# Turning the normed tiles of two blocks inside down projections, and moving a sequence's last output tiles

## The chip, the cores and the metric

One Trainium2 chip. The program runs on all 8 cores, each on its own 2 of the 16 sequences, with no exchange between cores. The metric is the device time of the slowest core, in microseconds (us), median of the runs. About 0.2% (5.1 us) is what a measurement of this kernel can tell from no change.

## What is computed

One layer: a half-step SwiGLU feed-forward, a mixer (a Fourier group beside grouped-query attention), a second half-step feed-forward, and a final norm. Cut to what matters here:

```python
x = x + 0.5 * swiglu(rms_norm(x, ffn1_norm), ffn1_w_gate, ffn1_w_up, ffn1_w_down)
h = rms_norm(x, mix_norm)
u = h @ w_in
...
x = x + jnp.concatenate([f_out, a_out], axis=-1) @ w_out
x = x + 0.5 * swiglu(rms_norm(x, ffn2_norm), ffn2_w_gate, ffn2_w_up, ffn2_w_down)
y = rms_norm(x, final_norm)
```

with `swiglu(h) = (silu(h @ w_gate) * (h @ w_up)) @ w_down`. A sequence has 2048 positions, the model 1024 channels, the feed-forward 2752 inner features. x is float32; matmul inputs are bfloat16.

## The kernel before, in words

A sequence is 16 tiles T of 128 positions, in 4 blocks of 4 tiles (block b holds T = 4b to 4b+3; the third block is b = 2, the fourth b = 3). The inner features are cut into 6 groups: group 0 is short (one chunk of 128 and a half chunk of 64), groups 1 to 5 have four chunks of 128. x stays in SBUF as tiles `xs`; weights, the products and other short-lived data share `arena`.

For each group and block the work is a **gate_up** (per chunk 8 matmuls for the gate, line 1202, or 1196 for the half chunk, and 8 for up, line 1206; ScalarE takes silu of the gate from PSUM, line 1310; VectorE multiplies it with up, line 1516, or 1513 for the half chunk) and a **down** (per tile two halves of 512 columns, line 1228, each with one matmul per chunk; VectorE adds each half from PSUM to x, line 1530, the *addition* below). The products of a block go to one of two buffers by turns, so a gate_up may run ahead of the down of the block before. Gate and up use PSUM banks 0 to 3. The halves of a down take the four banks 4 to 7 in a ring, and so do the transposes described next: each taker waits until the bank's last content was read.

Before the first group a tile must be normed and turned. ScalarE squares and sums a tile (`sq`, line 1285), GpSimd makes the reciprocal root for four tiles (`rs`, lines 975 and 978), VectorE writes the normed tile to one of four `hbuf` buffers (`h`, line 1492), and the tile is turned so that channels lie on partitions, in `hm` (`tr`). In the first feed-forward of the first sequence TensorE turns it with 8 transposes (line 1033) into one bank of the ring, and the bank is copied to `hm` by ScalarE for even T (line 1292) or VectorE for odd T (line 1466). Everywhere else nearly all tiles are turned by a DMA on SyncE's queue (line 810), and TensorE has no part in it.

All engines run in program order over one list of tags that `Schedule.build` writes: each engine's program walks the list and issues its own part of each tag, with semaphores between. So the place of a tag in the list sets its place in every queue at once. `gate_up(..., per=...)` puts tags behind each chunk, `down(..., between)` behind each tile, `turn_block` gives four ring banks and puts four `tr`, and `norm_tiles` spreads the four norm steps of a block over the chunks of a gate_up.

At the **seam** the second feed-forward of sequence 0 and the first of sequence 1 are woven together, so that TensorE has work while tiles are normed. The finished tiles of sequence 0 get their final norm there (tag `y`): ScalarE scales the tile (line 1355), GpSimd multiplies it with the gain (line 984), SyncE stores it (line 874). `gain n "m"` loads the gain of the mixer's norm into the buffer that the last `y` reads, and waits for that `y`.

Of the kernel before, what the change touches and what calls it, by code (L numbers as in the profile page):

```python
# [192 lines left out]
class Schedule:  # L193
# [64 lines left out]
    def down(self, s, which, gi, tb, between=((), (), (), ())):  # L258

        for tt in range(4):  # L260
            for dh in range(2):
                self.give(("dn", s, which, gi, 4 * tb + tt, dh))
            self.put("dn", s, which, gi, 4 * tb + tt)
            for tag in between[tt]:
                self.put(*tag)

    def middle_groups(self, s, which, first):
# [140 lines left out]
    def build(self):  # L408
# [28 lines left out]
        self.gate_up(0, 1, 1, 0, chunks=(2, 3))  # L437
        self.down(0, 1, 0, 1)
        self.down(0, 1, 1, 0)
        self.gate_up(0, 1, 1, 1, [(0, 1, 2)])  # L440
        self.put("ld", 0, 1, 2)
        self.turn_block(0, 1, 2)
        for b in (2, 3):
            self.gate_up(0, 1, 0, b)
            self.down(0, 1, 1, b - 1)
            self.gate_up(0, 1, 1, b, [(0, 1, b + 1)] if b < 3 else ())
            if b < 3:
                self.turn_block(0, 1, b + 1)
            self.down(0, 1, 0, b)
        for s in range(NSEQ):  # L450

            prev = self.middle_groups(s, 1, (1, 3))
# [15 lines left out]
            q = lambda *Ts: self.squares(s, "m", *Ts)  # L468
# [5 lines left out]
            for j, (b, c) in enumerate(order):  # L474
# [5 lines left out]
                if c:  # L480
                    T = 4 * b + c - 1
# [65 lines left out]
            n = s + 1  # L547
            q = lambda a, *Ts: self.squares(n if a == 1 else s, a, *Ts)
            t = lambda a, *Ts: self.tiles(n if a == 1 else s, a, *Ts)
# [20 lines left out]
            self.down(n, 1, 0, 1, [[], q("f", 12), [], q("f", 13)])  # L570
            self.gate_up(n, 1, 0, 2, per=(q("f", 14), q("f", 15)))
            self.down(n, 1, 1, 1, [q(1, k) for k in range(12, 16)])
            self.gate_up(n, 1, 1, 2, per=[t(1, 12), t(1, 13), t(1, 14), t(1, 15)])
            self.down(n, 1, 0, 2, [t("f", k) for k in range(12, 16)])
            self.down(n, 1, 1, 2)
            self.put("ld", n, 1, 2)
            self.put("gain", n, "m")
            self.gate_up(n, 1, 0, 3)
            self.gate_up(n, 1, 1, 3)
            self.down(n, 1, 0, 3)  # L580
        return self

# [1059 lines left out]
def _lows(down):  # L1642
    return np.ascontiguousarray(np.stack([_rows(down[GROUPS[g][0][0]:GROUPS[g][0][0] + 512]) for g in range(1, NG)]))


def _short(gate, up, down):
    wide = _rows(np.concatenate([gate[:, 0:128], up[:, 0:128]], axis=1))
    half = _rows(np.concatenate([gate[:, 2688:2752], up[:, 2688:2752]], axis=1))
    low = np.concatenate([np.zeros((64, D), np.float32), down[2688:2752]], axis=0)
    return np.ascontiguousarray(np.concatenate([wide, half, down[0:128], low], axis=1))  # L1650
# [47 lines left out]
```

## Time and profile before

| what | us |
|---|---|
| median of 3 runs | 2553.07 |
| lowest and highest run | 2551.28, 2553.17 |
| the profiled execution, its own time | 2551.16 |
| its span on the slowest core (core 4) | 2549.6 |
| spans of the eight cores | 2543.0 to 2549.6 |
| TensorE (PE) busy, of that span | 2496.3 (98%) |
| VectorE (DVE), ScalarE (ACT), GpSimd (POOL) busy | 1180.8, 941.5, 226.2 |

The span reaches from a core's first to its last instruction; the time of the execution has 1.6 us around it. PE's busy time counts a matmul from start to modelled end, and the ends overlap the next matmul, so PE at 98% isn't PE at its best rate: where its clock is low it is busy too. The clock that was granted to PE stands in a column of its own (1.00 is 2.4 GHz, 0.50 is 1.2 GHz, what lies between is a mean over the stretch).

### The profile page before, as it was taken

The numbers are of one execution on the slowest core, as the hardware profiler recorded it, in microseconds if no ns is written. First come the engines' busy times: TensorE is split into PE (matmuls) and PEld (weight loads), VectorE is DVE, ScalarE is ACT, GpSimd is POOL, SyncE is SP. The second block draws the span as 40 slices with busy tenths as digits, with TensorE's granted clock in tenths as the row PEclk, the third lists the DMA queues.
The fourth block names the chain that finished last, engine by engine and source line by source line (L and its number), as shares of the span: only waits on it lengthen the run. The fifth ranks groups of instructions, "written<-read, shape, count | busy, mean of one in ns | idle before, by whom it ended". The sixth has DMA issues, their size and how long they took to land.

```text
span 2549.6 us, 43079 instructions; the slowest of 8 cores (2543.0 to 2549.6 us)
## 1 busy us (share of the span) xinstructions
PE 2496.3 (98%) x15422; PEld 1214.9 (48%) x15422; DVE 1180.8 (46%) x1786; ACT 941.5 (37%) x1268; POOL 226.2 (9%) x274
## 2 busy tenths in 40 slices
PE   8999999999999999999999999999999999999997
PEld 3444444456665444444444444444566644444443
DVE  4544443675334533333555433347553454344436
ACT  3311111479998111111342111126899951111113
POOL 2000000150000100000232000004200010000001
PEclk9999999999999999999999999999999999999999
DMA  9321333443212703312556320244232133202303
GB/s 224 53 54 21 50 50 63 116 108 76 76 22 45 141 1 50 50 29 43 133 142 139 68 50 2 49 124 101 66 76 76 35 64 63 34 17 50 50 1 132
DMA packets 129229, 174.92 MB, mean 69 GB/s; under 512 B 97152, under 2 KB 97536, under 8 KB 125184
## 3 DMA queue, kind: packets, MB, share of 16 engines
q0 software_dynamic: 17520, 79.83, 19.1%
q1 hardware_dynamic: 111504, 92.33, 12.8%
q8 instruction: 131, 2.15, 0.4%
q14 instruction: 74, 0.61, 0.1%
HBM read 197.69 MB, written 29.36 MB: 89 GB/s over the span
## 4 chain that ended last, share of the span: by engine, by line
PE 94%; DVE 2%; issue 2%; DMA 1%; ACT 1%; POOL 0%; DVEq 0%; SPq 0%; POOLq 0%; ACTq 0%
PE pp L1228 23%; PE pp L1206 23%; PE pp L1202 23%; PE pp L1046 9%; PE pp L1061 5%; PE pp L1141 4%; PE pp L1074 2%; PE pp L1242 2%; PE pp L1196 1%; DMA arena<-ffn_chunks 1%; PE pp L1106 1%; PE pp L1117 1%; DVE xs L1530 0%; ACT arena L1362 0%; PE pp L1258 0%
## 5 line engine op out<-in xcount | busy, mean ns | idle before, releaser
L1310 ACT ACTIVATE arena<-pp 128x512 f32<-128x512 f32 x352 | 209.9, 596 | 1451.2 <-PE pp L1202 1409.7
L1202 PE MATMUL pp<-hm,arena 128*128 128x512 bf16 x2672 | 633.0, 380 | 5.5 <-DVE hm L1466 2.8
L1516 DVE TENSOR_TENSOR arena<-pp,arena 128x512 bf16<-128x512 f32 x336 | 232.3, 692 | 874.0 <-PE pp L1206 872.3
L1206 PE MATMUL pp<-hm,arena 128*128 128x512 bf16 x2688 | 636.3, 380 | 0.0
L1228 PE MATMUL pp<-arena 128*128 128x512 bf16 x2688 | 614.2, 380 | 9.6 <-DVE xs L1530 9.2
L1530 DVE SCALAR_TENSOR_TENSOR xs<-pp,xs 128x512 f32<-128x512 f32 x768 | 503.1, 687 | 111.4 <-PE pp L1228 71.7
L1362 ACT ACTIVATE arena<-pp 128x1024 bf16<-128x1024 f32 x512 | 495.0, 1021 | 25.1 <-PE pp L1046 11.9
L1228 PEld LDWEIGHTS pp<-arena 128*128 128x128 bf16 x2688 | 262.6, 98 | 350.3 <-issue 44.1
L1202 PEld LDWEIGHTS pp<-hm,arena 128*128 128x128 bf16 x2672 | 260.9, 98 | 322.9 <-issue 10.3
L1206 PEld LDWEIGHTS pp<-hm,arena 128*128 128x128 bf16 x2688 | 263.1, 98 | 318.0 <-issue 2.2
L1046 PE MATMUL pp<-arena 128*128 128x512 bf16 x1024 | 304.1, 379 | 1.9 <-ACT arena L1362 0.7
L1061 PEld LDWEIGHTS pp<-arena 128*128 128x128 bf16 x4096 | 189.3, 97 | 116.1 <-issue 3.7
L1061 PE MATMUL pp<-arena 128*128 128x65 bf16 x4096 | 203.2, 193 | 2.5 <-issue 2.0
L1141 PE MATMUL pp<-xs,arena 128*128 128x512 bf16 x512 | 154.3, 379 | 0.8 <-DVE arena L1445 0.8
L915 POOL DMA_DIRECT2D arena<-ffn_chunks x80 | 43.1, 559 | 1079.9 <-PE pp L1228 1079.8
L1285 ACT ACTIVATE junk<-xs 128x1024 bf16<-128x1024 f32 x104 | 109.6, 1054 | 62.0 <-DVE xs L1530 30.8
L1492 DVE SCALAR_TENSOR_TENSOR hbuf<-xs,rstd,gbuf 128x1024 bf16<-128x1024 f32 x96 | 123.2, 1304 | 18.8 <-DMA gbuf<-ffn_norm 9.9
L1046 PEld LDWEIGHTS pp<-arena 128*128 128x128 bf16 x1024 | 94.9, 97 | 75.5 <-issue 42.2
L1454 DVE TENSOR_TENSOR xs<-pp,xs 128x512 f32<-128x512 f32 x64 | 44.1, 691 | 137.2 <-PE pp L1141 136.4
L975 POOL TENSOR_SCALAR svar<-ssq 128x4 f32<-128x4 f32 (+1 forms) x38 | 8.9, 235 | 884.6 <-ACT junk L1285 488.6
L1242 PE MATMUL pp<-hm,arena 128*128 128x512 bf16 x320 | 75.6, 379 | 1.4 <-DVE xs L1553 1.4
L1074 PE MATMUL pp<-hm,xs 128*128 128x512 bf16 x256 | 72.6, 379 | 0.0
(105 smaller groups left out, 1031.8 us busy)
## 6 DMA issues: line engine op xcount, KB each, us to landing
arena<-ffn_chunks POOLq DMA_DIRECT2D x80, 512.0 KB, 12.6
arena<-ffn_down POOLq DMA_DIRECT2D x20, 1024.0 KB, 21.2
y<-xs SPq DMA_DIRECT2D x32, 512.0 KB, 2.7
xs<-x SPq DMA_DIRECT2D x28, 512.0 KB, 8.6
park<-xs SPq DMA_DIRECT2D x24, 512.0 KB, 4.3
xs<-park SPq DMA_DIRECT2D x24, 512.0 KB, 10.7
xs<-rope SPq DMA_DIRECT2D x8, 512.0 KB, 5.5
xs<-csmat SPq DMA_DIRECT2D x4, 1024.0 KB, 11.3
```

What stands on the lines that cost most here:

```text
L1046: ins = pe.matmul(bank(bk), lhsT=kT[h][:, kc * 128:(kc + 1) * 128], rhs=qT[:, c, qb * 512:qb * 512 + 512], start=True, stop=True)
L1061: ins = pe.matmul(accum(h)[:, j, 0:65], lhsT=PT[n % 4][:, q:q + 128], rhs=Vt[:, kc, h, 0:65], start=(kc == 0 and j == 0), stop=(kc == 15 a ...
L1074: ins = pe.matmul(bank(b), lhsT=win_f(s)[:, k, g * 128:(g + 1) * 128], rhs=hm[:, k, blk * 512:blk * 512 + 512], start=(k == 0), stop=(k == 7))
L1141: ins = pe.matmul(bank(b), lhsT=lhs, rhs=wout(s)[:, k, dh * 512:(dh + 1) * 512], start=(k == 0), stop=(k == 7))
L1202: ins = pe.matmul(bank(q), lhsT=wg(ci, d), rhs=rhs(d), start=(d == 0), stop=(d == 7))
L1206: ins = pe.matmul(bank(q + 1), lhsT=wu(ci, d), rhs=rhs(d), start=(d == 0), stop=(d == 7))
L1228: ins = pe.matmul(bank(b), lhsT=lhs, rhs=wd[:, ci, dh * 512:(dh + 1) * 512], start=(ci == 0), stop=(ci == n_c - 1))
L1242: ins = pe.matmul(bank(q), lhsT=lhs, rhs=hm[:, d, b * 512:b * 512 + 512], start=(d == 0), stop=(d == 7))
L1310: act.activation(out=out, in_=bank(k % 2 * 2, 64 if half else 128), func=AF.Silu).then_inc(*tick("silu", tag[1:]))
L1362: act.activation(out=PT[n % 4], in_=pp[n % 2][:, :], func=AF.Exp, scale=0.125).then_inc(*tick("exp", (s, n)))
L1516: dve.tensor_tensor(out=actb[o % 2][:, ci, :], in0=bank(k % 2 * 2 + 1), in1=silub[k % 2], op=ALU.mult) \
L1530: dve.scalar_tensor_tensor(out=x, in0=bank(bank_of[("dn", s, which, gi, T, dh)]), scalar=0.5, in1=x, op0=ALU.mult, op1=ALU.add).then_inc(* ...
```

## The change

In sequence 0, the transposes of the third and fourth block no longer stand together after a gate_up (32 in a row, while the fourth normed tile is still being made), but one to two tiles at a time behind the tiles of a down projection: `h` of T+3 and `tr` of T behind the first tile, `tr` of T+1 and T+2 behind the second, `tr` of T+3 behind the third. For the third block this is the down of group 1, block 1; for the fourth that of group 1, block 2. The order of the blocks moves with them: the down of group 1 now follows its own gate_up (with the short down of group 0, block 2, between them in the second case), where the gate_up of group 0 of the next block stood between. The short down of group 0, block 2 leaves its place behind the fourth block's turning. Since `down` now has `tr` tags of TensorE among those put between its tiles, it gives them a bank of the ring.

At the seam, tiles 12 to 15 of sequence 1 are normed behind the first, second and third chunk (two, one, one) in place of one behind each of the four. The `y` of tiles 12 to 15 of sequence 0 go from behind the tiles of the short down of block 2 to behind the chunks of the gate_up of group 1, block 3; the `gain` load follows them, and the weight loads of group 2 (`ld`) now stand ahead of the `y` on GpSimd's queue.

```diff
--- before.py
+++ after.py
@@ -262,6 +262,8 @@
                 self.give(("dn", s, which, gi, 4 * tb + tt, dh))
             self.put("dn", s, which, gi, 4 * tb + tt)
             for tag in between[tt]:
+                if tag[0] == "tr" and tag[1:3] == (0, 1):
+                    self.give(("T",) + tag[1:])
                 self.put(*tag)
 
     def middle_groups(self, s, which, first):
@@ -437,16 +439,20 @@
         self.gate_up(0, 1, 1, 0, chunks=(2, 3))
         self.down(0, 1, 0, 1)
         self.down(0, 1, 1, 0)
-        self.gate_up(0, 1, 1, 1, [(0, 1, 2)])
-        self.put("ld", 0, 1, 2)
-        self.turn_block(0, 1, 2)
-        for b in (2, 3):
-            self.gate_up(0, 1, 0, b)
-            self.down(0, 1, 1, b - 1)
-            self.gate_up(0, 1, 1, b, [(0, 1, b + 1)] if b < 3 else ())
-            if b < 3:
-                self.turn_block(0, 1, b + 1)
-            self.down(0, 1, 0, b)
+        q = lambda *Ts: self.squares(0, 1, *Ts)
+        h = lambda *Ts: [("h", 0, 1, T) for T in Ts]
+        tr = lambda T: [("tr", 0, 1, T)]
+        for b in (1, 2):
+            T = 4 * b + 4
+            self.gate_up(0, 1, 1, b, per=(q(T, T + 1), q(T + 2, T + 3), h(T, T + 1), h(T + 2)))
+            if b == 1:
+                self.put("ld", 0, 1, 2)
+            else:
+                self.down(0, 1, 0, 2)
+            self.down(0, 1, 1, b, [h(T + 3) + tr(T), tr(T + 1) + tr(T + 2), tr(T + 3), []])
+            self.gate_up(0, 1, 0, b + 1)
+        self.gate_up(0, 1, 1, 3)
+        self.down(0, 1, 0, 3)
         for s in range(NSEQ):
 
             prev = self.middle_groups(s, 1, (1, 3))
@@ -570,13 +576,13 @@
             self.down(n, 1, 0, 1, [[], q("f", 12), [], q("f", 13)])
             self.gate_up(n, 1, 0, 2, per=(q("f", 14), q("f", 15)))
             self.down(n, 1, 1, 1, [q(1, k) for k in range(12, 16)])
-            self.gate_up(n, 1, 1, 2, per=[t(1, 12), t(1, 13), t(1, 14), t(1, 15)])
-            self.down(n, 1, 0, 2, [t("f", k) for k in range(12, 16)])
+            self.gate_up(n, 1, 1, 2, per=[t(1, 12, 13), t(1, 14), t(1, 15), ()])
+            self.down(n, 1, 0, 2)
             self.down(n, 1, 1, 2)
             self.put("ld", n, 1, 2)
+            self.gate_up(n, 1, 0, 3)
+            self.gate_up(n, 1, 1, 3, per=[t("f", k) for k in range(12, 16)])
             self.put("gain", n, "m")
-            self.gate_up(n, 1, 0, 3)
-            self.gate_up(n, 1, 1, 3)
             self.down(n, 1, 0, 3)
         return self
```

Line numbers of the changed kernel are higher by 6 in the engine programs: 1202 becomes 1208, 1228 becomes 1234, 1033 becomes 1039, 1530 becomes 1536, 1492 becomes 1498, 1466 becomes 1472, 1516 becomes 1522.

**PE, third block of sequence 0.** Before: the fourth chunk of gate_up of group 1, block 1, the 32 transposes, the short gate_up of block 2, and the down of group 1, block 1.

```order
L1202 MATMUL pp<-hm,arena 128x512 x8
L1206 MATMUL pp<-hm,arena 128x512 x8
L1033 MATMUL pp<-mats_sb,hbuf 128x128 x32
L1202 MATMUL pp<-hm,arena 128x512 x8
L1206 MATMUL pp<-hm,arena 128x512 x8
L1196 MATMUL pp<-hm,arena 128x512 x8
L1228 MATMUL pp<-arena 128x512 x32
```

And the same place of the changed kernel:

```order
L1208 MATMUL pp<-hm,arena 128x512 x8
L1212 MATMUL pp<-hm,arena 128x512 x8
L1234 MATMUL pp<-arena 128x512 x8
L1039 MATMUL pp<-mats_sb,hbuf 128x128 x8
L1234 MATMUL pp<-arena 128x512 x8
L1039 MATMUL pp<-mats_sb,hbuf 128x128 x16
L1234 MATMUL pp<-arena 128x512 x8
L1039 MATMUL pp<-mats_sb,hbuf 128x128 x8
L1234 MATMUL pp<-arena 128x512 x8
L1208 MATMUL pp<-hm,arena 128x512 x8
```

The transposes are the same 32; each group of them now has a tile of the down (8 matmuls) ahead of it, and the last has one behind it before the short gate_up needs the turned tiles.

**DVE, the fourth block of sequence 0**, changed kernel, from the third chunk's product of gate_up of group 1, block 2 to the first product of the next gate_up (before, the four `hbuf` rows, the two copies and the additions stood apart, in that order):

```order
L1498 SCALAR_TENSOR_TENSOR hbuf<-xs,rstd,gbuf 128x1024 x2
L1522 TENSOR_TENSOR arena<-pp,arena 128x512
L1498 SCALAR_TENSOR_TENSOR hbuf<-xs,rstd,gbuf 128x1024
L1536 SCALAR_TENSOR_TENSOR xs<-pp,xs 128x512 x10
L1498 SCALAR_TENSOR_TENSOR hbuf<-xs,rstd,gbuf 128x1024
L1536 SCALAR_TENSOR_TENSOR xs<-pp,xs 128x512 x2
L1472 COPY hm<-pp 128x8x128
L1536 SCALAR_TENSOR_TENSOR xs<-pp,xs 128x512 x2
L1472 COPY hm<-pp 128x8x128
L1536 SCALAR_TENSOR_TENSOR xs<-pp,xs 128x512 x2
L1522 TENSOR_TENSOR arena<-pp,arena 128x512
```

One normed tile stands ahead of the eight additions of the short down (and the first two of the next), the other behind them, and each copy behind the additions of a tile.

**DVE at the seam.** Before: the gate_up of group 1, block 2 of sequence 1, with one normed tile behind each of the four products, and then the additions of two downs.

```order
L1516 TENSOR_TENSOR arena<-pp,arena 128x512
L1492 SCALAR_TENSOR_TENSOR hbuf<-xs,rstd,gbuf 128x1024
L1516 TENSOR_TENSOR arena<-pp,arena 128x512
L1492 SCALAR_TENSOR_TENSOR hbuf<-xs,rstd,gbuf 128x1024
L1516 TENSOR_TENSOR arena<-pp,arena 128x512
L1492 SCALAR_TENSOR_TENSOR hbuf<-xs,rstd,gbuf 128x1024
L1516 TENSOR_TENSOR arena<-pp,arena 128x512
L1492 SCALAR_TENSOR_TENSOR hbuf<-xs,rstd,gbuf 128x1024
L1530 SCALAR_TENSOR_TENSOR xs<-pp,xs 128x512 x16
```

And now:

```order
L1522 TENSOR_TENSOR arena<-pp,arena 128x512
L1498 SCALAR_TENSOR_TENSOR hbuf<-xs,rstd,gbuf 128x1024 x2
L1522 TENSOR_TENSOR arena<-pp,arena 128x512
L1498 SCALAR_TENSOR_TENSOR hbuf<-xs,rstd,gbuf 128x1024
L1522 TENSOR_TENSOR arena<-pp,arena 128x512
L1498 SCALAR_TENSOR_TENSOR hbuf<-xs,rstd,gbuf 128x1024
L1522 TENSOR_TENSOR arena<-pp,arena 128x512
L1536 SCALAR_TENSOR_TENSOR xs<-pp,xs 128x512 x16
```

Between the fourth product and the first addition nothing is left on VectorE.

## Rows read from the trace of the kernel before

**Rows 1.** The page's head and its first part: busy us, share, instructions of each engine.

```profile
span 2549.6 us, 43079 instructions; the slowest of 8 cores (2543.0 to 2549.6 us)
...
PE 2496.3 (98%) x15422; PEld 1214.9 (48%) x15422; DVE 1180.8 (46%) x1786; ACT 941.5 (37%) x1268; POOL 226.2 (9%) x274
```

**Rows 2.** The waits of PE over the whole span: us in total, times, longest.

```profile
PE pp L1033 <- DVE hbuf L1492: 7.6, 8, 1.5
```

**Rows 3.** Timeline of PE, third block: start, length, instruction, [idle before, releaser].

```profile
79.69 1.06 PE L1033 MATMUL pp<-mats_sb,hbuf 128*128 128x128 bf16 x16
...
82.16 0.61 PE L1033 MATMUL pp<-mats_sb,hbuf 128*128 128x128 bf16 x8 [1.42 <-DVE hbuf L1492]
...
85.10 3.57 PE L1202 MATMUL pp<-hm,arena 128*128 128x512 bf16 x8 [1.14 <-DVE hm L1466]
...
93.10 7.07 PE L1228 MATMUL pp<-arena 128*128 128x512 bf16 x32
```

**Rows 4.** Timeline of PE, fourth block.

```profile
113.82 1.06 PE L1033 MATMUL pp<-mats_sb,hbuf 128*128 128x128 bf16 x16
...
117.94 0.84 PE L1228 MATMUL pp<-arena 128*128 128x512 bf16 x2
...
123.08 0.61 PE L1189 MATMUL pp<-xs 128*128 128x128 bf16 x8
```

**Rows 5.** Timeline of DVE, third block.

```profile
80.02 0.69 DVE L1516 TENSOR_TENSOR arena<-pp,arena 128x512 bf16<-128x512 f32 x1 [0.38 <-PE pp L1206]
...
80.63 2.47 DVE L1492 SCALAR_TENSOR_TENSOR hbuf<-xs,rstd,gbuf 128x1024 bf16<-128x1024 f32 x2
...
83.02 0.68 DVE L1466 COPY hm<-pp 128x1024 bf16<-128x1024 bf16 x1
```

**Rows 6.** Timeline of DVE, the additions of one short down projection.

```profile
55.63 4.87 DVE L1530 SCALAR_TENSOR_TENSOR xs<-pp,xs 128x512 f32<-128x512 f32 x8
```

**Rows 7.** Timeline of PE, earlier places with the same kinds of work.

```profile
27.29 0.59 PE L1228 MATMUL pp<-arena,acth 128*128 128x512 bf16 x2 [1.30 <-DVE acth L1513]
...
39.44 1.95 PE L1033 MATMUL pp<-mats_sb,hbuf 128*128 128x128 bf16 x32
...
54.64 0.59 PE L1228 MATMUL pp<-arena 128*128 128x512 bf16 x2
...
58.97 7.07 PE L1228 MATMUL pp<-arena 128*128 128x512 bf16 x32
```

**Rows 8.** Timeline of ACT: one copy of a turned tile.

```profile
80.39 1.02 ACT L1292 ACTIVATE hm<-pp 128x1024 bf16<-128x1024 bf16 x1 [1.52 <-PE pp L1033]
```

**Rows 9.** Windows, core 4: length, busy of PE to POOL, PEclk, DMA, GB/s.

```profile
25.00:31.00 6.00, 4.68 (x20) 1.46 (x19) 3.84 (x7) 3.32 (x6) 0.00 (x0) 1.00 1.05 313
```

**Rows 10.** Timeline of PE at the seam.

```profile
1365.20 0.59 PE L1228 MATMUL pp<-arena 128*128 128x512 bf16 x2
...
1369.76 0.38 PE L1228 MATMUL pp<-arena 128*128 128x512 bf16 x1 [2.67 <-DVE xs L1530]
...
1372.61 7.89 PE L1228 MATMUL pp<-arena 128*128 128x512 bf16 x32
```

**Rows 11.** Timeline of DVE at the seam.

```profile
1362.70 1.28 DVE L1492 SCALAR_TENSOR_TENSOR hbuf<-xs,rstd,gbuf 128x1024 bf16<-128x1024 f32 x1
...
1366.15 2.86 DVE L1492 SCALAR_TENSOR_TENSOR hbuf<-xs,rstd,gbuf 128x1024 bf16<-128x1024 f32 x1
...
1368.93 4.86 DVE L1530 SCALAR_TENSOR_TENSOR xs<-pp,xs 128x512 f32<-128x512 f32 x8
```

**Rows 12.** Timeline of POOL at the seam.

```profile
1365.57 10.28 POOL L984 TENSOR_TENSOR xs<-xs,gbuf 128x1024 f32<-128x1024 f32 x4 [12.42 <-ACT xs L1355]
```

**Rows 13.** The cores: span and mean granted clock of core 1.

```profile
core 1: 2547.7 us, clock 0.996
```

**Rows 14.** Windows of 80 to 94 us, core 1 above, core 4 below.

```profile
80.00:94.00 14.00, 10.85 (x67) 5.37 (x65) 6.01 (x8) 3.23 (x4) 0.00 (x0) 0.88 1.06 156
...
80.00:94.00 14.00, 10.85 (x59) 4.94 (x57) 5.06 (x6) 3.23 (x4) 0.00 (x0) 0.76 1.05 166
```

## Prediction

> **What bounds the kernel now.** I read the page first: TensorE is busy for 98% of the span [rows 1], so a change that adds or removes no matmul can only win TensorE's idle time, or time in which its clock is low. The waits of TensorE come next: 7.6 us are waits of the transposes for VectorE's normed tiles [rows 2]. Then the timelines of TensorE and VectorE where the diff cuts, and the granted clock by stretches. I work on core 4, the slowest, and come to the others at the end.
>
> *Third block.* The transposes start at 79.69, when only two of four normed tiles are ready. TensorE waits 1.42 us for the third, a little for the fourth, 1.14 for the last copy, and then runs the first gate matmuls of the short gate_up in 3.57 us for eight [rows 3]. In eight at the full rate there are 1.73 (7.07 for 32, less the 0.17 of the last one's tail, is 6.90) [rows 3]. So the clock has fallen to 1.2 GHz behind the gaps; the granted clock of 80 to 94 is 0.76 [rows 14]. From 79.69 to the down at 93.10 are 13.41 us [rows 3]. Needed are 32 transposes, which took 1.95 with a tail of 0.2 where nothing held them [rows 7], so 1.73, and three groups of eight, 5.18: 6.91. **Lost: 6.5**, of it 2.8 by the clock (85.10 to 93.10 is 8.00 for 5.18) and 3.7 idle.
>
> *Fourth block.* From 113.82 over the transposes and the short down to 123.08 are 9.26 us, for 1.73 + 3.45 (16 matmuls) = 5.18 [rows 4]. **Lost: 4.1**, of it 1.7 by the clock: 117.94 to 123.08 is 5.14 for 3.45.
>
> *Seam.* VectorE comes to the fourth normed tile only behind the fourth product, and it takes 2.86 us there, against 1.28 for the one before, while GpSimd multiplies four output tiles with the gain [rows 11, 12]. The additions start at 1368.93, and TensorE, out of banks, waits 2.67 us [rows 10, 11]. The short down takes 1365.20 to 1372.61, 7.41 us, and the down behind it 7.89 instead of 7.07, again a low clock [rows 3, 10].
>
> **The change, part by part.** The matmuls, transposes, copies, norms and additions are the same in number. What changes is what stands beside them.
>
> *Third block, inside the down of block 1.* I lay VectorE's queue against TensorE's, with 79.69 as the start of the down. VectorE: product 80.02 to 80.71, third normed tile to 81.83 (two in 2.47, each 1.2 behind the other), two additions at a pace of 0.61 (eight in 4.87) to 83.1, fourth normed tile to 84.3, two additions to 85.5, copy (0.68) to 86.1 [rows 5, 6]. TensorE: tile one needs the last product only for its seventh matmul, at 80.99, so it runs through to 81.42; 8 transposes 0.43; tile two needs the bank of the first addition (82.5) at 82.72: no wait; 16 transposes to 84.45; tile three needs the bank of tile two's first half, whose addition ends at 84.9: **0.6 us idle**; then the banks are free in time, ScalarE's copies (1.02 each) too [rows 8]. The down ends at 88.97, and the last copy, behind the additions of tile three at 87.8, ends near 88.5. So no wait before the short gate_up. Bounds: 0.2, if each VectorE step is a little shorter; 2.0, if the last copy misses the end by what one addition and one copy take. I take 0.6. Gain 6.5 - 0.6 = **5.9**.
>
> *Fourth block.* Here the short down, 16 matmuls in 3.45 us, is bound by VectorE already: its eight additions take 4.87 [rows 6], and where nothing precedes them it takes 4.33 (54.64 to 58.97) [rows 7]. Now the third normed tile stands ahead of them. From the end of the gate_up: product to 1.0, normed tile to 2.2, additions ending at 2.8, 3.5 and so on by 0.61. TensorE does two tiles by 1.73 and waits to 3.0 (1.25 us), then 0.18 for each of the next three halves; the short down ends at 5.24, not 3.45: 1.8 idle. In the down behind it the first tile ends at 7.15, tile two at 9.3, and tile three waits 0.35 behind the fourth normed tile: the whole ends at 14.4, where 3.45 + 1.73 + 6.90 = 12.1 are work. New loss **2.3**, gain 4.1 - 2.3 = **1.8**. Bounds 1.5 and 3.5, the latter with the 1.2 us of another normed tile on the path.
>
> *Does the clock hold in these gaps?* The nearest place is the first short down, where TensorE waited 1.30 us and then ran at VectorE's pace [rows 7]: the granted clock of 25 to 31 is 1.00 with 1.3 us of non-busy time [rows 9]. It is almost the pattern that I expect for the fourth block, so I count nothing for the clock. The pattern before, gap on gap between bare transposes, is the one that goes.
> The Trainium skill, page "TensorE: Matmul & The Clock Gate", section "A second HAM failure mode: psum-queue depth-cycling", speaks against this: micro-idles between matmul groups that cycle through PSUM banks make the clock oscillate. The row above does not show it for short gaps; by that rule both new downs would run partly at the low level, and it is the rival of the clock below.
>
> *Seam.* The four normed tiles now stand behind the first three products, where VectorE sits idle, and no output tile is multiplied beside them; the squares' root was ready before the first one anyway. The first addition can follow the fourth product at once, and the short down should take the 4.33 of its like [rows 7]: 7.41 - 4.33 = 3.1. Without the long gap the next down keeps its clock: 7.89 - 7.07 = 0.8. Gain **3.9**; bounds 2.7 (a core that had no low clock there) and 4.1.
>
> *What is moved past what.* The output tiles (four of GpSimd in 10.28 us, 2.6 each [rows 12]) go behind chunks that take 3.45 each, so they fit; ScalarE's part lies between two silus. SyncE's stores and the gain load come some 20 us later, and behind them stand only loads for the mixer and the stores before it, hundreds of us off. The weight load of group 2 on GpSimd now runs ahead of the multiplies, so it is earlier. VectorE's product isn't slowed: the eight additions beside the multiplies took 4.86 as ever [rows 11]. Zero for all of these.
>
> *Sum on core 4:* 5.9 + 1.8 + 3.9 = 11.6, span 2549.6 to 2538.0. But 5.3 of it is clock (2.8 + 1.7 + 0.8), and other cores had less of that to lose. Core 1 ends at 2547.7 [rows 13] with a granted clock of 0.88 in 80 to 94 where core 4 has 0.76 [rows 14], half the loss; with half of the 5.3 everywhere it wins 8.9 and ends at 2538.8. The quickest core of before (2543.0 [rows 1]) wins its idle time only, some 6, and ends at 2537. So the slowest core is another, near 2539, and the gain in the span 10.8. The profiled execution took 2551.16 against a median of 2553.07. From the first this gives 2540.4, from the second 2542.3; the slower runs probably hold more low clock at these places, part of which goes too. I say **2541.5**.
>
> **The rivals.**
> (a) *The clock falls once in the new downs* (the short down of block 2 is the place). For: on core 4 the low clock followed 2.0 us of gaps in the fourth block. Against: rows 9. Price: as in the third block, 2.8: **2544.3**.
> (b) *VectorE can't follow*, in both turned downs it becomes the bound, each copy comes late and the short gate_up waits: the 7.7 of the two blocks shrinks to nothing and the seam alone is left: 2553.07 - 3.9 = **2549.2**. Against: VectorE's work in the third block's down (two norms, eight additions, two copies: 2.4 + 4.9 + 1.3 = 8.6 us) just equals TensorE's 8.63; for: there is no slack in that.
> (c) *The seam does not do what it says*: the normed tiles or the moved multiplies only shift the wait to the next gate_up. Then 2541.5 + 3.9 = **2545.4**.
> (d) *Slower*: the bank pacing holds both turned downs at 1.2 GHz for their whole length. Each has 8.63 us of work, so 17.3 are added to the 2.9 idle, against 10.6 removed and 3.9 at the seam: 2553.07 + 5.7 = **2558.8**. It decides from 23 us at half clock on (11.6 lost); the longest low stretch that I saw is some 6 us long.
>
> **How the numbers follow.** Forecast 0.67, (a) 0.16, (c) 0.06, (b) 0.08, (d) 0.03. The forecast's own bounds: with the idle at its least (0.2 and 1.5) and the whole 11.6 on the slowest core, 2538; with it at its most (2.0, 3.5) and the seam at 2.7, 2545.3. The range takes in (a) and (c) and leaves out (b) and (d) and some tail: **2537.5 to 2547.5**. About 0.2%, 5.1 us, is what can be told from no change, so faster means below 2548: 0.88 (forecast, (a), (c), and none of (b)); same 0.09; slower 0.03.
>
> **What would show it.** Right: no wait over 0.8 us in the third block's turned down, one of some 1.25 in the short down of block 2, a normed tile of 1.28 in all of the seam, no 2.67 there, and a PEclk of 1.00 from 80 to 130 on every core, with all cores' spans within some 2 us of each other. Wrong: a matmul group of 3 us or more behind the new gaps (a), waits of the short gate_up for the copies (b), or a wait of over 1 us for additions at the seam (c).

## The result and the profile after

The changed kernel takes **2544.09 us** (median; lowest 2542.32) against 2553.17 for the kernel before beside it: a ratio of 0.9963, with a 95% interval of 0.9948 to 0.9978. It is faster, by 9.1 us between these medians; 11.6 were forecast. In some executions of each kernel one die runs at a lower clock throughout: ratios and means over the cores are taken without them, but medians hold them (without them the two here are 2543.1 and 2553.1), and where few are left the stage lengths are used instead.

The page's head and the cores (span and mean granted TensorE clock of each), kernel after:

```profile
span 2540.7 us, 42785 instructions; the slowest of 8 cores (2534.3 to 2540.7 us)
...
core 0: 2540.7 us, clock 0.997
core 1: 2539.2 us, clock 0.997
...
core 3: 2539.1 us, clock 0.997
core 4: 2538.0 us, clock 0.996
```

Core 4, on which the sum was made, went from 2549.6 to 2538.0, as forecast to the tenth (in part by luck, see below). But it isn't the slowest any more: core 0 is, at 2540.7. The lines of the engine programs stand 6 higher now (L1033 is L1039, L1228 is L1234).

Timeline of TensorE, core 4, kernel after: the down of block 1, with the third block's transposes inside, then the short down of block 2, the start of the down behind it (114.38) and its end (123.35). Columns: start, length, engine, line, out<-in, count, [idle before, releaser].

```profile
80.76 1.89 PE L1234 MATMUL pp<-arena 128*128 128x512 bf16 x8
82.49 0.61 PE L1039 MATMUL pp<-mats_sb,hbuf 128*128 128x128 bf16 x8
82.93 1.89 PE L1234 MATMUL pp<-arena 128*128 128x512 bf16 x8
84.66 1.06 PE L1039 MATMUL pp<-mats_sb,hbuf 128*128 128x128 bf16 x16
86.12 1.89 PE L1234 MATMUL pp<-arena 128*128 128x512 bf16 x8 [0.41 <-DVE xs L1536]
87.85 0.61 PE L1039 MATMUL pp<-mats_sb,hbuf 128*128 128x128 bf16 x8
88.29 1.89 PE L1234 MATMUL pp<-arena 128*128 128x512 bf16 x8
90.02 1.89 PE L1208 MATMUL pp<-hm,arena 128*128 128x512 bf16 x8
...
93.47 1.89 PE L1202 MATMUL pp<-hm,arena 128*128 128x512 bf16 x8
...
109.01 0.59 PE L1234 MATMUL pp<-arena 128*128 128x512 bf16 x2
...
111.98 0.38 PE L1234 MATMUL pp<-arena 128*128 128x512 bf16 x1 [1.08 <-DVE xs L1536]
...
114.38 1.89 PE L1234 MATMUL pp<-arena 128*128 128x512 bf16 x8
...
123.35 0.61 PE L1195 MATMUL pp<-xs 128*128 128x128 bf16 x8
...
128.02 1.89 PE L1202 MATMUL pp<-hm,arena 128*128 128x512 bf16 x8
```

What to see: where [rows 3] had gaps of 1.42 and 1.14 us and then 3.57 for eight matmuls, there is one wait of 0.41, and the eight gate matmuls behind the down take 1.89 (with their tail), at the high clock. The down with the transposes inside (the turned down) takes 80.76 to 90.02, 9.26 us (9.28 forecast). Short down and turned down of block 2 take 109.01 to 123.35, 14.34 (14.4 forecast), with the wait that the third normed tile makes, 1.08 (1.25 forecast).

VectorE, same core, in the third block and in the short down of block 2:

```profile
81.10 0.69 DVE L1522 TENSOR_TENSOR arena<-pp,arena 128x512 bf16<-128x512 f32 x1 [0.38 <-PE pp L1212]
81.71 1.28 DVE L1498 SCALAR_TENSOR_TENSOR hbuf<-xs,rstd,gbuf 128x1024 bf16<-128x1024 f32 x1
82.90 1.28 DVE L1536 SCALAR_TENSOR_TENSOR xs<-pp,xs 128x512 f32<-128x512 f32 x2
84.10 1.28 DVE L1498 SCALAR_TENSOR_TENSOR hbuf<-xs,rstd,gbuf 128x1024 bf16<-128x1024 f32 x1
85.29 1.28 DVE L1536 SCALAR_TENSOR_TENSOR xs<-pp,xs 128x512 f32<-128x512 f32 x2
86.49 0.68 DVE L1472 COPY hm<-pp 128x1024 bf16<-128x1024 bf16 x1
...
109.96 1.28 DVE L1498 SCALAR_TENSOR_TENSOR hbuf<-xs,rstd,gbuf 128x1024 bf16<-128x1024 f32 x1
111.15 4.87 DVE L1536 SCALAR_TENSOR_TENSOR xs<-pp,xs 128x512 f32<-128x512 f32 x8
```

This is the queue as the prediction laid it out: norm, two additions, norm, two additions, copy, without a gap.

The seam, core 4, kernel after: TensorE (from the start of the short down on), then VectorE, then GpSimd.

```profile
1358.07 0.59 PE L1234 MATMUL pp<-arena 128*128 128x512 bf16 x2
...
1362.30 7.07 PE L1234 MATMUL pp<-arena 128*128 128x512 bf16 x32
...
1372.65 1.89 PE L1202 MATMUL pp<-hm,arena 128*128 128x512 bf16 x8
```

```profile
1355.57 1.28 DVE L1498 SCALAR_TENSOR_TENSOR hbuf<-xs,rstd,gbuf 128x1024 bf16<-128x1024 f32 x1
1358.41 0.69 DVE L1522 TENSOR_TENSOR arena<-pp,arena 128x512 bf16<-128x512 f32 x1 [1.57 <-PE pp L1212]
1359.07 4.88 DVE L1536 SCALAR_TENSOR_TENSOR xs<-pp,xs 128x512 f32<-128x512 f32 x8
```

```profile
1378.20 2.35 POOL L990 TENSOR_TENSOR xs<-xs,gbuf 128x1024 f32<-128x1024 f32 x1 [14.95 <-ACT xs L1361]
```

The last normed tile takes 1.28 instead of 2.86 and stands ahead of the last product, the additions follow that product at once, and the 2.67 us wait of [rows 10] is gone: 1358.07 to 1362.30 is 4.23 us (4.33 forecast), and the down behind is at 7.07. GpSimd's multiplies come 20 us behind the start of the short down, where they had come 0.4 us behind it [rows 10, 12], and one at a time.

**Lengths by stage.** The half chunk of the short gate_ups (L1202 after, L1196 before) is a mark that every core passes. "Blocks" is from the one ahead of the third block to the one behind the fourth (47.07, 93.47, 128.02 on core 4 after; 46.01 and 127.75 before, plus the 6.90 of the down of block 2, which then lay behind the mark). "Seam" is from the one ahead of the seam to the one behind (1335.63, 1372.65). "Rest" is the span less both.

| us | core 0 | 1 | 2 | 3 | 4 | 5 | 6 | 7 | mean |
|---|---|---|---|---|---|---|---|---|---|
| blocks before | 84.8 | 86.2 | 88.7 | 84.7 | 88.6 | 86.4 | 88.8 | 88.6 | 87.1 |
| blocks after | 80.9 | 80.9 | 80.9 | 80.9 | 80.9 | 80.9 | 80.9 | 80.9 | 80.9 |
| seam before | 41.1 | 40.8 | 41.1 | 39.8 | 41.0 | 39.8 | 41.1 | 41.0 | 40.7 |
| seam after | 37.0 | 37.0 | 37.0 | 37.0 | 37.0 | 37.0 | 37.0 | 37.0 | 37.0 |
| rest before | 2417.9 | 2420.7 | 2419.0 | 2418.5 | 2419.9 | 2419.0 | 2419.4 | 2419.4 | 2419.2 |
| rest after | 2422.8 | 2421.2 | 2416.3 | 2421.1 | 2420.0 | 2421.7 | 2419.0 | 2422.2 | 2420.6 |

Two things are to be seen. The changed stages now last equally long on all eight cores, to 0.02 us, since the granted clock is 1.00 in them everywhere (windows of 79 to 131 and 1300 to 1400 us, all cores; core 4's first is shown here, with PEclk ahead of the last two columns). And the rest of the program, which the change doesn't touch, varies by 6.5 us from core to core (2416.3 to 2422.8; 2.8 before).

```profile
79.00:131.00 52.00, 49.75 (x279) 23.85 (x278) 32.26 (x45) 14.91 (x23) 1.76 (x4) 1.00 0.48 89
```

Between the quickest core of the kernel after (2) and the slowest (0), 2.6 us arise ahead of the third block, 2.8 between the blocks and the seam, and 1.0 behind the seam. Core 0 waits where core 4 doesn't (timelines of TensorE, core 0, kernel after):

```profile
36.65 1.89 PE L1208 MATMUL pp<-hm,arena 128*128 128x512 bf16 x8 [1.65 <-DMA arena<-ffn_chunks]
...
616.28 0.40 PE L1091 MATMUL pp<-cw,arena 128*128 128x128 bf16 x4 [1.88 <-issue]
...
1303.79 1.89 PE L1208 MATMUL pp<-hm,arena 128*128 128x512 bf16 x8 [1.63 <-DMA hm<-hbuf]
```

### The profile page after: what moved, and what is told of

It reads as the page before. It is cut to its first block, busy times and chain, and to the rows that moved or that the text cites. A ratio compares the mean times of both kernels' runs of the same rounds, so it can differ in the third digit from the quotient of the medians.

```text
span 2540.7 us, 42785 instructions; the slowest of 8 cores (2534.3 to 2540.7 us)
## 1 busy us (share of the span) xinstructions
PE 2471.1 (97%) x15128; PEld 1212.5 (48%) x15422; DVE 1178.4 (46%) x1786; ACT 941.5 (37%) x1268; POOL 225.5 (9%) x274
## 4 chain that ended last, share of the span: by engine, by line
PE 93%; issue 2%; DVE 2%; DMA 1%; ACT 1%; POOL 0%; SPq 0%; DVEq 0%; POOLq 0%; ACTq 0%
PE pp L1234 23%; PE pp L1212 23%; PE pp L1208 22%; PE pp L1052 9%; PE pp L1067 5%; PE pp L1147 4%; PE pp L1248 2%; PE pp L1080 2%; DMA xs<-x 1%; PE pp L1202 1%; DVE xs L1536 1%; ACT arena L1368 1%; PE pp L1112 0%; PE pp L1123 0%; PE pp L1264 0%
## 5 line engine op out<-in xcount | busy, mean ns | idle before, releaser
L1208 PE MATMUL pp<-hm,arena 128*128 128x512 bf16 x2620 | 625.7, 379 | 9.4 <-DVE hm L1472 2.3
L1212 PE MATMUL pp<-hm,arena 128*128 128x512 bf16 x2631 | 629.9, 379 | 3.0
L1234 PE MATMUL pp<-arena 128*128 128x512 bf16 x2629 | 607.6, 379 | 11.5 <-DVE xs L1536 8.2
L1234 PEld LDWEIGHTS pp<-arena 128*128 128x128 bf16 x2688 | 261.6, 98 | 348.7 <-issue 44.2
L1052 PE MATMUL pp<-arena 128*128 128x512 bf16 x1005 | 300.2, 379 | 6.4 <-ACT arena L1368 1.3
L1067 PEld LDWEIGHTS pp<-arena 128*128 128x128 bf16 x4096 | 189.3, 97 | 115.0 <-issue 2.6
L1067 PE MATMUL pp<-arena 128*128 128x65 bf16 x4096 | 203.1, 193 | 1.6 <-issue 1.0
L1147 PE MATMUL pp<-xs,arena 128*128 128x512 bf16 x456 | 138.0, 379 | 2.6 <-ACT arena L1368 1.3
L1248 PE MATMUL pp<-hm,arena 128*128 128x512 bf16 x310 | 74.9, 379 | 1.9 <-DVE xs L1559 1.4
```

The source lines that it names most:

```text
L1052: ins = pe.matmul(bank(bk), lhsT=kT[h][:, kc * 128:(kc + 1) * 128], rhs=qT[:, c, qb * 512:qb * 512 + 512], start=True, stop=True)
L1067: ins = pe.matmul(accum(h)[:, j, 0:65], lhsT=PT[n % 4][:, q:q + 128], rhs=Vt[:, kc, h, 0:65], start=(kc == 0 and j == 0), stop=(kc == 15 a ...
L1147: ins = pe.matmul(bank(b), lhsT=lhs, rhs=wout(s)[:, k, dh * 512:(dh + 1) * 512], start=(k == 0), stop=(k == 7))
L1208: ins = pe.matmul(bank(q), lhsT=wg(ci, d), rhs=rhs(d), start=(d == 0), stop=(d == 7))
L1212: ins = pe.matmul(bank(q + 1), lhsT=wu(ci, d), rhs=rhs(d), start=(d == 0), stop=(d == 7))
L1234: ins = pe.matmul(bank(b), lhsT=lhs, rhs=wd[:, ci, dh * 512:(dh + 1) * 512], start=(ci == 0), stop=(ci == n_c - 1))
```

## The experiments

Diffs are against the changed kernel. The mean over the eight cores' spans, averaged over the executions that the ratios use, is 2546.7 before and 2539.0 after; the slowest core is at 2550.2 to 2550.5 (by the set of runs) and 2541.5.

### Is the gain the sum of its parts?

**blocks_only** undoes the seam:

```diff
-            self.gate_up(n, 1, 1, 2, per=[t(1, 12, 13), t(1, 14), t(1, 15), ()])
-            self.down(n, 1, 0, 2)
+            self.gate_up(n, 1, 1, 2, per=[t(1, 12), t(1, 13), t(1, 14), t(1, 15)])
+            self.down(n, 1, 0, 2, [t("f", k) for k in range(12, 16)])
...
+            self.put("gain", n, "m")
...
-            self.gate_up(n, 1, 1, 3, per=[t("f", k) for k in range(12, 16)])
-            self.put("gain", n, "m")
+            self.gate_up(n, 1, 1, 3)
```

> The seam is as before the change, the two blocks are as after it. My theory (three separate stalls, each removed by its own part): from the start of the third block's down to the next short gate_up 9.3 us, the fourth block's short down and down 14.3 us, clock 1.00 from 80 to 130 us on all cores; at the seam the 2.67 us wait and the normed tile of some 2.9 us are back. Some 3 to 4 us slower than the full change, 5 to 7 faster than before. Rival (the blocks alone give all, the seam's gain is lost elsewhere): the same time as the full change within 1 us.

**seam_only** undoes the blocks (the whole schedule of the blocks is that of the kernel before; its middle is shown):

```diff
-            self.down(0, 1, 1, b, [h(T + 3) + tr(T), tr(T + 1) + tr(T + 2), tr(T + 3), []])
-            self.gate_up(0, 1, 0, b + 1)
...
+            self.gate_up(0, 1, 0, b)
+            self.down(0, 1, 1, b - 1)
+            self.gate_up(0, 1, 1, b, [(0, 1, b + 1)] if b < 3 else ())
+            if b < 3:
+                self.turn_block(0, 1, b + 1)
+            self.down(0, 1, 0, b)
```

> The two blocks are as before the change, the seam as after it. My theory: the gaps of 1.42, 0.59 and 1.14 us and the low clock behind them are back in the third block on most cores, the short down at the seam takes 4.0 to 4.3 us and the down behind it 7.07; 3 to 4 us faster than before, 5 to 7 slower than the full change. Rival (the clock at the seam and in the blocks hang together, or the seam's gain is spent on another wait): no faster than before by over 1 us.

Measured: blocks_only 2546.45 (ratio 0.9978, 0.9969 to 0.9988), seam_only 2550.32 (0.9997, 0.9976 to 1.0019, unclear by the total time). By the mean of the cores they are 2541.6 and 2543.4 (2543.9 if seam_only's profiled execution is counted, in which cores 0 and 1 took over 2560): 5.1 us from the blocks and 3.3 from the seam, 8.4 together, beside 7.7 for both at once. The stages say it more sharply. In blocks_only the blocks last 80.95 on every core and the seam 39.75 (four cores) or 40.8 to 41.1 (the other four), in seam_only the seam lasts 37.03 on every core. **The two parts add**, and neither hides the other. One thing came out otherwise than expected: in seam_only the gaps of the third block are back on every core, but the low clock behind them on two (3 and 5) of the six cores other than 0 and 1, not on most; the blocks last 84.8 on the remaining four. The seam's old rows are back in blocks_only (core 0; VectorE, then TensorE):

```profile
1360.20 2.86 DVE L1498 SCALAR_TENSOR_TENSOR hbuf<-xs,rstd,gbuf 128x1024 bf16<-128x1024 f32 x1
```

```profile
1363.81 0.38 PE L1234 MATMUL pp<-arena 128*128 128x512 bf16 x1 [2.67 <-DVE xs L1536]
...
1366.63 7.99 PE L1234 MATMUL pp<-arena 128*128 128x512 bf16 x32
```

### What at the seam does it?

**norms_only** makes the normed tiles sooner and leaves the output tiles (and the `gain` load behind them) where they were; **outputs_only** moves the output tiles alone.

First the edit of norms_only, then that of outputs_only:

```diff
-            self.down(n, 1, 0, 2)
+            self.down(n, 1, 0, 2, [t("f", k) for k in range(12, 16)])
...
+            self.put("gain", n, "m")
...
-            self.gate_up(n, 1, 1, 3, per=[t("f", k) for k in range(12, 16)])
-            self.put("gain", n, "m")
+            self.gate_up(n, 1, 1, 3)
```

```diff
-            self.gate_up(n, 1, 1, 2, per=[t(1, 12, 13), t(1, 14), t(1, 15), ()])
+            self.gate_up(n, 1, 1, 2, per=[t(1, 12), t(1, 13), t(1, 14), t(1, 15)])
```

> The full change, but at the seam the output tiles stay behind the tiles of the short down; only the normed tiles are a chunk sooner. Theory (the place of the last normed tile is what costs; GpSimd only lengthens it): the normed tiles take 1.28 us, since no multiply is beside them, the additions start at once and keep their pace of 0.61 beside the multiplies, the stretch between the two half chunks at the seam takes 37.0 us as with the full change: the same time within 1 us. Rival (GpSimd's multiplies beside the short down are what costs): a wait of over 1 us for additions in the short down remains and it is 2 us or more slower.

> The full change, but at the seam the normed tiles stay one behind each chunk; only the output tiles are moved. Theory: the last normed tile stands ahead of the additions and takes 1.28 us, not 2.86; the wait of the short down is 2.67 less 1.58 = 1.1 us, as in the fourth block of the full change, the clock holds; the stretch between the half chunks takes 38.2 us for 37.0: some 1.2 us slower than the full change on each core. Rival (all of the wait comes from GpSimd): a wait below 0.3 us and the full change's time.

Measured: norms_only 2542.16 (0.9961, 0.9947 to 0.9976), its seam 37.03 on all cores, which is the whole gain. outputs_only 2544.64 (0.9971, 0.9959 to 0.9984), its seam 38.17 on all cores, 1.14 more. norms_only, core 0, VectorE and then GpSimd:

```profile
1354.25 1.28 DVE L1498 SCALAR_TENSOR_TENSOR hbuf<-xs,rstd,gbuf 128x1024 bf16<-128x1024 f32 x1
...
1357.75 4.88 DVE L1536 SCALAR_TENSOR_TENSOR xs<-pp,xs 128x512 f32<-128x512 f32 x8
```

```profile
1357.12 9.32 POOL L990 TENSOR_TENSOR xs<-xs,gbuf 128x1024 f32<-128x1024 f32 x4 [12.42 <-ACT xs L1361]
```

The eight additions run beside the four multiplies and take 4.88, as alone: once no normed tile stands there, **moving the outputs gives nothing more**. In outputs_only the fourth normed tile still stands behind the last product, but no multiply runs beside it (core 0; VectorE, then TensorE):

```profile
1360.65 1.28 DVE L1498 SCALAR_TENSOR_TENSOR hbuf<-xs,rstd,gbuf 128x1024 bf16<-128x1024 f32 x1
```

```profile
1362.68 0.38 PE L1234 MATMUL pp<-arena 128*128 128x512 bf16 x1 [1.08 <-DVE xs L1536]
```

So the old seam's loss, 39.75 - 37.02 = 2.7 us where the clock held, is 1.1 for the tile's place in VectorE's queue and 1.6 for its slowing beside the multiplies (2.86 - 1.28). Moving the outputs takes away the 1.6 alone, moving the tiles takes away both; a third piece, 1.1 to 1.4 of low clock, came on six cores of eight in the kernel before.

### Is it the transposes' place, or only the new order of the downs?

**bulk_behind_down** keeps the order of the downs but changes two things in each block: all four normed tiles go ahead of the downs, and the 32 transposes stand in a row behind the block's own down:

```diff
-            self.gate_up(0, 1, 1, b, per=(q(T, T + 1), q(T + 2, T + 3), h(T, T + 1), h(T + 2)))
+            self.gate_up(0, 1, 1, b, per=(q(T, T + 1), q(T + 2, T + 3), h(T, T + 1), h(T + 2, T + 3)))
...
-            self.down(0, 1, 1, b, [h(T + 3) + tr(T), tr(T + 1) + tr(T + 2), tr(T + 3), []])
+            self.down(0, 1, 1, b)
+            self.turn_block(0, 1, b + 1)
```

> The order of the blocks is the new one, but all four normed tiles are made behind the gate_up's chunks and the 32 transposes stand together behind the down. Theory A (the order is what counts: the normed tiles are ready before the transposes, and the interleaving is worth little): no wait for a normed tile, but one of about 1.2 us for the last copy ahead of the short gate_up in each block, as at 42 us, the clock holds on all cores; the third block takes some 10.3 us where the full change took 9.3, the fourth some 15.5 for 14.3: 2.2 us slower than the full change. Theory B (the interleaving keeps the clock up): the bare transposes with a gap behind them lower the clock again, and it is 5 us or more slower than the full change on the cores where this happens.

Measured: 2546.76 (0.998, 0.997 to 0.999). Blocks: 84.64 on six cores, 85.63 on core 5, 87.75 on core 0, against 80.94. Where the clock holds it is 3.7 us slower than the change, 1.4 of it in the third block and 2.3 in the fourth; theory A had 2.2 in all, as it left out what a second normed tile ahead of the short down costs there (the 2.28 us wait; 0.9 by the next experiment). The rest comes with the transposes in a row, behind which TensorE waits for the last copy (1.26 in the fourth block). Core 0, TensorE:

```profile
112.83 0.38 PE L1234 MATMUL pp<-arena 128*128 128x512 bf16 x1 [2.28 <-DVE xs L1536]
...
115.43 8.29 PE L1234 MATMUL pp<-arena 128*128 128x512 bf16 x32
123.56 1.95 PE L1039 MATMUL pp<-mats_sb,hbuf 128*128 128x128 bf16 x32
126.77 0.61 PE L1195 MATMUL pp<-xs 128*128 128x128 bf16 x8 [1.26 <-DVE hm L1472]
127.99 3.47 PE L1208 MATMUL pp<-hm,arena 128*128 128x512 bf16 x8 [0.61 <-ACT cw L1304]
```

The down behind the 2.28 gap takes 8.29 instead of 7.07, and the eight matmuls behind the second group of gaps 3.47 instead of 1.89: the low clock, twice. Theory B had it behind the bare transposes; it came there once, on core 0, and twice behind the gap in the short down (cores 0 and 5).

The 84.64 is also what the kernel before took on its two cores whose clock held in the blocks (84.7, cores 0 and 3). Counted as in the table, with a down moved from one side of the mark to the other, those cores took 49.46 in the third block and 35.29 in the fourth, bulk_behind_down 47.75 and 36.89, the change 46.39 and 34.55. So with the clock held, the new order with the transposes in a row wins 1.7 in the third block and, with two normed tiles ahead of the short down, loses 1.6 in the fourth. On the other six cores the kernel before lost a further 1.4 to 4.0 us to the low clock, which bulk_behind_down wins back on most.

### Does one longer wait bring the low clock?

**longer_gap** changes one thing, in the fourth block: both last normed tiles go ahead of the short down.

```diff
-            self.gate_up(0, 1, 1, b, per=(q(T, T + 1), q(T + 2, T + 3), h(T, T + 1), h(T + 2)))
+            self.gate_up(0, 1, 1, b, per=(q(T, T + 1), q(T + 2, T + 3), h(T, T + 1), h(T + 2) if b == 1 else h(T + 2, T + 3)))
...
-            self.down(0, 1, 1, b, [h(T + 3) + tr(T), tr(T + 1) + tr(T + 2), tr(T + 3), []])
+            self.down(0, 1, 1, b, [(h(T + 3) if b == 1 else []) + tr(T), tr(T + 1) + tr(T + 2), tr(T + 3), []])
```

> The full change, but in the fourth block both last normed tiles stand ahead of the short down's additions (the one that stood inside the down before is moved ahead). Theory (a longer single gap is what brings the clock down, bare transposes or not): the wait of the short down is 1.08 + 1.20 = 2.28 us, the later wait behind the second tile goes, the fourth block takes some 15.3 us for 14.3 where the clock holds, and the clock falls on some of the cores, as it did on 2 of 8 behind the same gap with the transposes behind the down; there it costs 1 to 2 us more. Rival (the transposes between matmuls keep the clock from falling): 1.00 on every core.

The wait is 2.28 us (2.27 on core 4) on all eight cores, and the stage goes from 34.55 to 35.47 on cores 0, 3, 6 and 7, whose clock held, and to between 36.35 and 36.91 on cores 1, 2, 4 and 5. In the fourth block this kernel differs from bulk_behind_down only in where the transposes stand; between their stages with the clock held (35.47 and 36.89) lie 1.4 us, which are the transposes' place, and between this and the change 0.9, which are the normed tile's. Core 5, TensorE:

```profile
112.92 0.38 PE L1234 MATMUL pp<-arena 128*128 128x512 bf16 x1 [2.28 <-DVE xs L1536]
...
115.51 3.12 PE L1234 MATMUL pp<-arena 128*128 128x512 bf16 x8
```

The eight matmuls behind the wait take 3.12 instead of 1.89. The total time (median 2562.47; ratio 0.9997, 0.9968 to 1.0027) says nothing here; the stage does.

### A better version

**norms_early** takes the 1.08 wait away: the squares and normed tiles of a block are made one step sooner, so that none stands between a last product and the additions.

```diff
-        self.down(0, 1, 1, 0)
+        self.down(0, 1, 1, 0, [self.squares(0, 1, T) for T in range(8, 12)])
...
-        tr = lambda T: [("tr", 0, 1, T)]
+        tr = lambda *Ts: [("tr", 0, 1, T) for T in Ts]
...
-            self.gate_up(0, 1, 1, b, per=(q(T, T + 1), q(T + 2, T + 3), h(T, T + 1), h(T + 2)))
+            self.gate_up(0, 1, 1, b, per=(h(T, T + 1), h(T + 2), h(T + 3), ()))
...
-            self.down(0, 1, 1, b, [h(T + 3) + tr(T), tr(T + 1) + tr(T + 2), tr(T + 3), []])
-            self.gate_up(0, 1, 0, b + 1)
+            self.down(0, 1, 1, b, [tr(T), tr(T + 1, T + 2), tr(T + 3), []])
+            self.gate_up(0, 1, 0, b + 1, per=(q(12, 13), q(14, 15)) if b == 1 else ((), ()))
```

> The squares of the third block's tiles stand in the down before, those of the fourth in the short gate_up before, and the four normed tiles behind the first three chunks, as the change does it at the seam; the transposes stand inside the downs as in the change. Theory (what is left of the loss is normed tiles on VectorE ahead of additions): the 0.41 us wait of the third block's down goes, the 1.08 us wait of the short down goes and its pace falls back to that of other short downs; third block 8.7 us for 9.3, fourth 13.1 for 14.3, some 1.7 us faster than the full change on each core. Rival (the additions alone bind in the turned down, the normed tiles fit beside them): waits of the same length remain, and the time is that of the full change within 0.5 us.

> The same kernel as norms_early, for more rounds: its two undisturbed runs were 2540.2 and 2541.4, 2 to 3 us below the full change. Theory: each core wins the 1.98 us that the third and fourth block showed, so the mean over the cores falls from 2539.0 to 2537.0 and the slowest from 2541.5 to 2539.5. Rival (the two runs were lucky in their start and their middle, where cores differ by 2 to 3 us): no difference from the full change.

The first set of runs left only two executions to compare (2540.19 and 2541.4; the median of all six is 2698.87), so the kernel was run again as norms_early_2: 2541.68 (0.996, 0.9945 to 0.9974). Its mean over the cores is 2536.0 (2537.0 expected) and its slowest core 2539.7 (2539.5 expected), beside 2539.0 and 2541.5 for the change. The blocks last 78.96 on all cores, 1.98 less than in the change, 0.56 in the third block and 1.42 in the fourth. The short down of block 2, core 4 of norms_early, VectorE:

```profile
104.94 1.28 DVE L1498 SCALAR_TENSOR_TENSOR hbuf<-xs,rstd,gbuf 128x1024 bf16<-128x1024 f32 x1
107.79 0.69 DVE L1522 TENSOR_TENSOR arena<-pp,arena 128x512 bf16<-128x512 f32 x1 [1.57 <-PE pp L1212]
108.44 4.88 DVE L1536 SCALAR_TENSOR_TENSOR xs<-pp,xs 128x512 f32<-128x512 f32 x8
```

The additions follow the product as at the seam. It is faster than before beyond doubt. Against the change, the stage is shorter for certain, while the total time can't resolve 2 us.

## Why the prediction was right or wrong

**Third and fourth block: right.** Core 4 gained 7.7 there, as forecast (5.9 + 1.8). The wait in the third was 0.41 instead of 0.6, in the short down 1.08 instead of 1.25; both stretches came out within 0.1 us. The gain hangs only in part on the transposes inside the down: 1.4 us in the fourth block (longer_gap against bulk_behind_down), and at most 1.4 in the third (bulk_behind_down); the rest is the new order, the place of the fourth normed tile, and the clock.

**The clock in the new gaps: right.** No group of 3 us or more stands behind them, so rival (a) did not come. But it was near: with 1.2 us more of the same gap, four of eight cores show it.
The rule of the Trainium skill that the prediction set against itself ("TensorE: Matmul & The Clock Gate", "A second HAM failure mode: psum-queue depth-cycling") says that frequent micro-idles on cycling PSUM banks make the clock go up and down. For short bank waits the trace disagrees: 13 waits of TensorE for the additions, 8.1 us in all on core 4 and none over 1.1, left the clock at 1.00 at those places. The low clock came behind single longer waits, which is another pattern than the rule's.

**VectorE follows: right.** Its queue was full through the third block's down, and TensorE waited 0.41. Rival (b) did not come.

**The seam: right in size, and only half of the edit was needed.** 4.0 us on core 4 for 3.9. The prediction named both the sooner normed tiles and the multiplies that are moved away. The multiplies did cost 1.6 of the old 2.7 us, as outputs_only shows, but norms_only shows that the sooner normed tiles alone win all of it. Rival (c) did not come.

**From core 4 to the slowest core: this step failed.** "So the slowest core is another, near 2539, and the gain in the span 10.8." It was 8.9 (2549.6 to 2540.7). The slowest-core step put each core's new span at its old one less what it gains at the three places, which takes the rest of a core's span to be the same in both executions. It held for cores 4 (2538.0) and 1 (2538.8 forecast, 2539.2), not for cores 3 and 0, the two quickest of before: for the quickest, core 3, 2537 was forecast, and they came to 2539.1 and 2540.7, since their rest is 2.6 and 4.9 longer. The table shows the rest moving by -2.7 to +4.9 us between two executions. That core 4's rest moved by only 0.2, so that its span came out to the tenth, was luck. "Within some 2 us of each other" failed for the same reason: 6.4. Before, low clock chose the slowest core, four of them within 0.8 us; after, the waits of the rest choose it. The slowest of eight after the change keeps some 2.5 us over the mean (3.4 to 3.7 before), and the gain at the slowest, over the executions that the ratios use, is 8.6 to 8.9.

**The mean** of the cores gained 9.9 in the two stages of the profiled pair and 8.5 in the span, as the rest was 1.4 longer, and 7.7 over the executions that the ratios use. Some 0.6 of the 1.4 are TensorE's waits put down to "issue" of 0.9 us and more (0.8 per core before, 1.4 after). Whether the rest is longer because of the change, or by chance, stays open: in the profiled executions of the other kernels with the new blocks it is 2419.3 to 2421.3 in the mean, and cores 4 to 7 of seam_only, with the old blocks, have 2418.4. That points to the change, but each is one execution.

**Range and sign.** 2544.09 lies in 2537.5 to 2547.5. That it is within 0.3 us of rival (a)'s 2544.3 is chance, since the clock did not fall. It is 2.6 over the forecast: 1.9 of that is the slowest-core step.

## What to carry to other kernels

When an engine waits for a bank, look at what stands in the other engine's queue ahead of the instruction that frees it. A normed tile that isn't needed for microseconds cost nearly its full length there (1.1 of 1.28 us), and here moving it one step sooner made it needless to move what slowed it.
Where tiles must be turned, put the transposes inside work that needs nothing from them, so that norm, addition and copy each get their time; a row of bare transposes gathered the waits into one place here, and on some cores the clock went with them.
Make the sum on one core, but forecast the slowest of eight with the spread of the untouched part in it: a change that evens out its own stage leaves that spread to set the time.

## What the runs showed of the hardware

**Gaps and the clock.** This is what the traces show from 26 us on, behind the start of the program. Of single waits in a short down, 1.08 us for a bank and 1.30 for a product [rows 7] lowered the clock on no core of any kernel here. At 2.28 us it fell on two of eight cores (bulk_behind_down) and four of eight (longer_gap); at 2.67, on six of eight before and four of eight in blocks_only. Outside the short downs the shortest single wait with a fall behind it is 1.88 us (norms_early, core 0, in attention; a group of eight matmuls takes 0.41 ahead of it and 0.65 behind it):

```profile
612.41 0.41 PE L1067 MATMUL pp<-arena 128*128 128x65 bf16 x8
614.70 0.40 PE L1091 MATMUL pp<-cw,arena 128*128 128x128 bf16 x4 [1.88 <-issue]
...
615.71 0.65 PE L1067 MATMUL pp<-arena 128*128 128x65 bf16 x8
```

The same 1.88 left the clock at 1.00 on core 0 after. Gaps of 1.42, 0.59 and 1.14 us between bare transposes did it on six of eight cores before, and on two of the same six in seam_only. The instructions were the same on all cores, and the waits nearly so; why some fall and others don't stays open. One fall cost 0.9 to 2.9 us.

**A normed tile beside a multiply.** It took 2.86 us instead of 1.28, and GpSimd's four multiplies 10.28 instead of 9.32, while additions with one operand in PSUM took 4.86 to 4.88 either way. The Trainium skill ("SBUF — State Buffer", "SBUF: two separate sides") says that VectorE and GpSimd share a port pair as an exclusive lock, which a VectorE instruction with two operands in SBUF takes, against a GpSimd one that reads SBUF; the rows here agree on both kinds.

**Waits that belong to no stage.** Waits of 1.0 to 2.4 us put down to "issue" stand in attention on some cores, at a few places that recur from kernel to kernel: ahead of the matmuls of L1091 near 616 us (1.88 on cores 0 and 7 after; none there before) and of L1067 near 625 us (L1061, near 631, before) and 1872. What they are, no run here shows.
